# A transformer step's feed-forward: seven block products for eight in its first map, and its hidden tiles in four groups

## The diff under test

A pair's first map is a 2 × 2 block product: weights in blocks A11, A12 (gate tile, first and second half of the input channels), A21, A22 (linear tile), activations in blocks B11, B12, B21, B22 (halves of the channels by halves of the tokens). It is made by Winograd's form of Strassen's scheme: seven block products of 4 × 3 = 12 matmuls of 320 columns, where the plain form has eight. The factors of some products are sums of blocks: S1 = A21 + A22, S2 = S1 − A11, S3 = A11 − A21, S4 = A12 − S2, up to signs, are made on VectorE for each pair, the four sums of activations once per layer; the sums are split into high and low parts like any other factor. The products, each in one PSUM bank, are added up by VectorE into the four output blocks. The first two pairs of each layer are made plainly, since the activations' sums are made meanwhile.

The hidden tiles come in four groups of 6, 6, 5 and 5; `G` holds one group, and after each group the output map runs with that group's share, its 8 tiles added to `x`. Weights land in four rows `ws`, their split parts in slots `GA`, `GB`, `GC`, `G3`, which also serve `w_o` and the output map. The sums for the next layer's modulation move from the first map to the output maps of the first layer.

```diff
+GROUPS = (6, 6, 5, 5)
+NG = len(GROUPS)
+G0 = [sum(GROUPS[:g]) for g in range(NG + 1)]
...
+PLAIN = 2
+FAST = G0[NG] - PLAIN
...
+B11, B21, B22, B12, B_T1, B_T2, B_T3 = range(7)
+B_T4 = B12
+PLACE = ((B11, B12), (B21, B22))
+T_ORDER = (B_T1, B_T3, B_T2, B_T4)
+GA, GB, GC, G3 = range(4)
...
+        slot = [at(o, f"slot{n}", [P, 2, w], F32R) for n, (o, w) in
+                enumerate(((ga_, 2 * HW), (gb_, 2 * HW), (gc_, 2 * HW), (g3_, HW)))]
+        short = [{n: at(o, f"short{i}_{n}", [P, 2, n * P], F32R) for n in set(GROUPS)}
+                 for i, o in enumerate((ga_, gb_, gc_))]
...
+        BANK = {1: 0, 2: 1, 6: 2, 7: 3, 5: 4, 3: 2, 4: 1}
+        OUT_BANKS = ((0, 4), (2, 3))
+        spare = ps[:, 5:6, :]
+        def product_bank(n):
+            return ps[:, BANK[n], 0:TH]
+        def two_products(n, m):
+            return ps[:, BANK[n]:BANK[m] + 1, 0:TH]
...
+            def seventh(n, w, q, form):
+                for k in range(HK):
+                    for i, (wi, ai) in enumerate(((0, 0), (0, 1), (1, 0))):
+                        at_ = q * HW + k * P
+                        mm = pe.matmul(product_bank(n), slot[w][:, wi, at_:at_ + P], HF[:, form, ai, k, :],
+                                       start=k == 0 and i == 0, stop=k == HK - 1 and i == 2)
+                mm.then_inc(prod[n], 1)
+            def pair(l, g, i):
+                n = fast(l, g, i)
+                first, top = i == fast_pairs(g)[0], n == l * FAST
+                def forms(j):
+                    if top:
+                        pe.wait_ge(t_lo, 4 * l + j)
+                def p1():
+                    pe.wait_ge(f_lo[GA], n + 1)
+                    if not first:
+                        pe.wait_ge(p1_copied, n)
+                    elif g == 0:
+                        pe.wait_ge(pl_a, (l + 1) * PLAIN)
+                    else:
+                        pe.wait_ge(x_made, x_done(l, g - 1, KD - 2))
+                    seventh(1, GA, 0, B11)
+                def p2():
+                    pe.wait_ge(f_lo[GC], n + 1)
+                    if not top:
+                        pe.wait_ge(c21_made, n)
+                    seventh(2, GC, 1, B21)
+                def p6():
+                    pe.wait_ge(f_lo[GB], n + 1)
+                    if not first:
+                        pe.wait_ge(c12_made, n)
+                    elif g == 0:
+                        pe.wait_ge(pl_b, (l + 1) * PLAIN)
+                    else:
+                        pe.wait_ge(x_made, x_done(l, g - 1, KD - 1))
+                    forms(3)
+                    seventh(6, GB, 0, B_T2)
+                def p5():
+                    if not first:
+                        pe.wait_ge(u3_made, n)
+                    forms(1)
+                    seventh(5, GA, 1, B_T1)
+                p1()
+                if first:
+                    p5()
+                    p6()
+                    p2()
+                else:
+                    p2()
+                    p6()
+                    p5()
+                seventh(7, GC, 0, B_T3)
+                pe.wait_ge(u2_made, n + 1)
+                seventh(3, GB, 1, B22)
+                pe.wait_ge(f_lo[G3], n + 1)
+                forms(4)
+                seventh(4, G3, 0, B_T4)
...
+            def outward(l, g, before={}):
+                n, last = GROUPS[g], fast(l, g, GROUPS[g] - 1)
+                def steps(c, kk):
+                    w = short[OUT_SLOT[c % 3]][n]
+                    for k in kk:
+                        if c == 0:
+                            pe.wait_ge(split, hidden_at(l, g, k))
+                        for i, (wi, ai) in enumerate(((0, 0), (0, 1), (1, 0))):
+                            for h in range(2):
+                                mm = pe.matmul(ps[:, OUT_BANKS[c % 2][h], 0:TH], w[:, wi, k * P:(k + 1) * P],
+                                               hidden_tile(k)[:, ai, h * TH:(h + 1) * TH],
+                                               start=k == 0 and i == 0, stop=k == n - 1 and i == 2)
+                    if k == n - 1:
+                        mm.then_inc(o_done, 1)
+                pe.wait_ge(o_lo, out_item(l, g, 0) + 1)
+                pe.wait_ge(p1_copied, last + 1)
+                pe.wait_ge(u3_made, last + 1)
+                steps(0, range(n - 1))
+                pe.wait_ge(o_lo, out_item(l, g, 1) + 1)
+                pe.wait_ge(c12_made, last + 1)
+                pe.wait_ge(c21_made, last + 1)
+                steps(1, range(2))
+                steps(0, [n - 1])
+                steps(1, range(2, n))
+                for c in range(2, KD):
+                    if c in before:
+                        before[c]()
+                    pe.wait_ge(o_lo, out_item(l, g, c) + 1)
+                    pe.wait_ge(x_made, x_done(l, g, c - 2))
+                    steps(c, range(n))
             def fill(l, p, place):
...
+                plain_pairs(l)
+                turn_group(late + AG_L, MODS_LATE)
+                next_group = rounds_next(l) // 2
+                for g in range(NG):
+                    for i in fast_pairs(g):
+                        if l + 1 < L and g == NG - 1 and i == 1:
+                            sum_group(spare, HALF0 // 4 + AG_E, acc2)
+                        if l + 1 < L and g == NG - 1 and i == 3:
+                            pe.wait_ge(mod_out, AG_L * (l + 1))
...
+            def pair_act(l, g, i):
+                pairs = fast_pairs(g)
+                if i != pairs[0]:
+                    gated(l, g, i - 1)
+                elif g:
+                    gc_hi(l, g, i)
+                g3_hi(l, g, i)
+                p1_copy(l, g, i)
+                if i != pairs[0]:
+                    hidden_hi(l, g, i - 1)
+                if i != pairs[-1]:
+                    ga_hi(l, g, i + 1)
+                    gc_hi(l, g, i + 1)
+                    gb_hi(l, g, i + 1)
+                else:
+                    out_hi(l, g, 0)
+                    out_hi(l, g, 1)
             def jobs_hi(l, jobs):
...
+            def low(w, n, landed):
+                ve.wait_ge(f_hi[w], n + 1)
+                hi, lo = [slot[w][:, i, :] if w == G3 else slot[w][:, i, :].rearrange("p (a k) -> p a k", a=2) for i in range(2)]
+                ve.tensor_tensor(lo, landed, hi.bitcast(F32), ALU.subtract).then_inc(f_lo[w], 1)
...
+            def sums_first(l, g, i):
+                n, q = fast(l, g, i), parity(g, i)
+                if n:
+                    ve.wait_ge(f_lo[GC], n)
+                for h in range(2):
+                    r, fills = FILLS["f", l, G0[g] + i, h]
+                    ve.wait_ge(ld_row[r], 16 * fills)
+                a21 = a_part(q, 2).rearrange("p (o k) -> p o k", o=1).to_broadcast([P, 2, HW])
+                ve.tensor_tensor(s3_s1(q), a11_a22(q), a21, ALU.add).then_inc(s_made, 1)
+            def sums_second(l, g, i):
+                n, q = fast(l, g, i), parity(g, i)
+                ve.wait_ge(s_made, 3 * n + 1)
+                if n:
+                    ve.wait_ge(f_lo[GB], n)
+                ve.tensor_tensor(s2_s4[:, 0, :], a_part(q, 2), a_part(q, 0), ALU.add).then_inc(s_made, 1)
+            def sums_third(l, g, i):
+                n, q = fast(l, g, i), parity(g, i)
+                ve.wait_ge(s_made, 3 * n + 2)
+                ve.tensor_tensor(s2_s4[:, 1, :], s2_s4[:, 0, :], a_part(q, 1), ALU.add).then_inc(s_made, 1)
...
+            def with_p1(l, g, i):
+                n, k = fast(l, g, i), (G0[g] + i) % 2
+                ve.wait_ge(p1_copied, n + 1)
+                ve.wait_ge(prod[2], n + 1)
+                ve.wait_ge(prod[6], n + 1)
+                ve.tensor_tensor(side[k], two_products(2, 6), broadcast(hid[k][:, 0, :]), ALU.add).then_inc(u2_made, 1)
+            def with_u2(l, g, i):
+                n, k = fast(l, g, i), (G0[g] + i) % 2
+                ve.wait_ge(prod[7], n + 1)
+                ve.wait_ge(prod[5], n + 1)
+                ve.wait_ge(u2_made, n + 1)
+                ve.tensor_tensor(hid[k], two_products(7, 5), broadcast(side[k][:, 1, :]), ALU.add).then_inc(u3_made, 1)
+            def with_w(l, g, i):
+                n, k = fast(l, g, i), (G0[g] + i) % 2
+                ve.wait_ge(prod[3], n + 1)
+                ve.wait_ge(u3_made, n + 1)
+                far = 3 if k == 0 else 59
+                ve.tensor_tensor(two[k][:, 1:far + 1:far - 1, :], two_products(3, 7), broadcast(hid[k][:, 1, :]), ALU.add)\
+                    .then_inc(c12_made, 1)
+            def with_u3(l, g, i):
+                n, k = fast(l, g, i), (G0[g] + i) % 2
+                ve.wait_ge(prod[4], n + 1)
+                ve.wait_ge(u3_made, n + 1)
+                ve.tensor_tensor(hid[k][:, 0, :], product_bank(4), hid[k][:, 0, :], ALU.add).then_inc(c21_made, 1)
+            def gate_product(l, g, i):
+                n, k = fast(l, g, i), (G0[g] + i) % 2
+                ve.wait_ge(silu_made, n + 1)
+                ve.wait_ge(c21_made, n + 1)
```

(244 more changed lines are left out.)

543 lines of the change are left out of this document (370 added, 173 removed).

## What the kernel has to compute

```python
x = x + g1 * (jnp.sum(gates * up, axis=2) @ w_o)
h2 = rmsnorm(x, norm2_g) * (1.0 + sc2) + sh2
a, b = jnp.split(h2 @ w_ffn_in, 2, axis=-1)          # 1024 -> 2 x 2816: the first map
return x + g2 * ((jax.nn.silu(a) * b) @ w_ffn_out)   # 2816 -> 1024: the output map
```

## Where the time went without the edit

| what | value |
|---|---|
| time, median of 3 runs | 2256.74 us (2254.01 to 2258.25) |
| span of the profiled execution | 2254.6 us |
| TensorE matmul busy (PE) | 2187.5 us, 97% of the span |
| TensorE weight load busy (PEld, overlaps PE) | 2065.9 us, 92% |
| VectorE busy (DVE) | 1068.8 us, 47% |
| ScalarE busy (ACT) | 694.9 us, 31% |
| DMA, mean rate over the span | 101 GB/s |

### Profiler output for the unedited kernel

The page is one execution under the profiler, slowest core; times in us unless marked ns, Lnnn a source line. Parts: engine busy times, 40 slices in busy tenths (PEclk is TensorE's granted clock), DMA queues, the critical chain, the costliest instruction groups (busy, mean ns, idle before and its releaser), DMA issues. The chain is left out here.

```text
span 2254.6 us, 36583 instructions
## 1 busy us (share of the span) xinstructions
PE 2187.5 (97%) x15289; PEld 2065.9 (92%) x15289; DVE 1068.8 (47%) x1832; ACT 694.9 (31%) x1058; POOL 0.2 (0%) x4
## 2 busy tenths in 40 slices
PE   8999999999999999999999999999999999999998
PEld 7988888889989899999989888888899899999997
DVE  5755655664455532223357265556644522322233
ACT  4223444443232221122232244444422322212221
POOL 0000000000000000000000000000000000000000
PEclk9999999999999999999999999999999999999998
DMA  6742411113324322122346234111133122212221
GB/s 255 280 148 96 128 52 48 56 48 117 136 70 158 121 82 80 58 74 83 140 145 228 85 106 117 45 58 59 48 113 140 57 75 74 93 56 75 74 79 70
DMA packets 70277, 227.24 MB, mean 101 GB/s; under 512 B 6800, under 2 KB 14608, under 8 KB 70032
## 3 DMA queue, kind: packets, MB, share of 16 engines
q1 hardware_dynamic: 70160, 225.59, 29.8%
HBM read 217.57 MB, written 6.55 MB: 99 GB/s over the span
## 5 line engine op out<-in xcount | busy, mean ns | idle before, releaser
L659 PE MATMUL lp<-H,wr 128*128 128x320 f32 x8928 | 1371.5, 311 | 16.8 <-DVE wr L1399 7.4
L659 PEld LDWEIGHTS lp<-H,wr 128*128 128x128 f32 x8928 | 1315.7, 188 | 47.0 <-issue 33.6
L1399 DVE TENSOR_TENSOR wr<-wst,wr 128x1024 fp32r<-128x1024 f32 (+2 forms) x232 | 317.9, 1370 | 323.8 <-ACT wr L1105 322.7
L1105 ACT ACTIVATE wr<-wst 128x1024 fp32r<-128x1024 f32 (+2 forms) x232 | 271.9, 1172 | 486.2 <-PE lp L659 415.1
L659 PE MATMUL lp<-G,wr 128*128 128x320 f32 x2112 | 311.1, 309 | 1.1 <-DVE wr L1399 1.1
L659 PEld LDWEIGHTS lp<-G,wr 128*128 128x128 f32 x2112 | 309.9, 188 | 2.2 <-issue 2.2
L659 PE MATMUL lp<-BR,wr 128*128 128x320 f32 x960 | 163.3, 316 | 8.5 <-DVE wr L1399 6.6
L1419 DVE SCALAR_TENSOR_TENSOR x<-lp,mod,x 128x128 f32 (+1 forms) x144 | 54.5, 434 | 230.2 <-PE lp L659 230.2
L659 PEld LDWEIGHTS lp<-BR,wr 128*128 128x128 f32 x960 | 145.5, 190 | 15.9 <-issue 11.6
L1601 DVE SCALAR_TENSOR_TENSOR acc<-sm,cds,acc 128x1024 f32<-128x1024 f32 x98 | 119.6, 1279 | 16.5 <-DMA sm<-adb 16.4
L1757 DVE TENSOR_TENSOR tmp<-lp,tmp 128x640 f32<-128x640 f32 x44 | 36.3, 824 | 166.5 <-PE lp L659 166.5
(11 more groups left out here) (166 smaller groups left out, 1255.4 us busy)
## 6 DMA issues: line engine op xcount, KB each, us to landing
wst<-wff SPq DMA_DIRECT2D x88, 512.0 KB, 3.6
wst<-wgu SPq DMA_DIRECT2D x64, 640.0 KB, 3.9
sm<-adb SPq DMA_DIRECT2D x28, 1024.0 KB, 6.6
wst<-win SPq DMA_DIRECT2D x24, 512.0 KB, 4.3
wst<-wfa SPq DMA_DIRECT2D x16, 768.0 KB, 4.2
bt<-bias SPq DMA_DIRECT2D x32, 320.0 KB, 3.2
wst<-wfb SPq DMA_DIRECT2D x16, 640.0 KB, 3.9
adae<-adb SPq DMA_DIRECT2D x8, 1024.0 KB, 15.5
```

The source lines that it names most:

```text
L659: mm = pe.matmul(out[:, h, 0:TH], w[wi], act[:, ai, k, h * TH:(h + 1) * TH], start=first and i == 0, stop=last and i == 2)
L1105: act.activation(high, landed, ACT.Copy).then_inc(w_hi[s], 1)
L1399: ve.tensor_tensor(low, landed, high, ALU.subtract).then_inc(w_lo[s], 1)
```

## Forecast, written ahead of the run

The prediction took TensorE's matmuls to bound the feed-forward, VectorE staying just under: 70 us for 480 matmuls less 10 us for seams and early sums gives 60 us off, so 2196 us, 2183 to 2222 us 8 times in 10.

## On the chip

The kernel now needs 3.5% less time.

The changed kernel takes 2178.36 us (median of 4 runs, 2176.8 to 2181.31) against 2256.68 us: 78.3 us less, a ratio of 0.9652 with a 95% interval of 0.9639 to 0.9666. The prediction was 2196 us with a range from 2183 us, so it gained more than the range allowed.

What follows compares the result with a forecast made beforehand.

Steps and rivals of the forecast that it cites:

- 480 × 146 ns = 70 us: First maps of both layers: 12 of 96 matmuls fewer in 20 pairs per layer, 146 ns each, gain 70 us.
- I take 10 us off the gain: Feed-forward: seams between first and output map, plus sums before the first fast pair, cut the gain from 70 to 60 us.
- 11.7 us of a pair's 12.3 us: Fast pair: added VectorE operations, summed by width, take 11.7 us against TensorE's 12.3 us, so VectorE runs at 95%.
- 0 to 0.4 us lost in a pair: Fast pair: VectorE, in fixed order behind the products, stays just under TensorE, losing 0 to 0.4 us a pair.
- half a microsecond: Seams between first map and output map: they grow from about 8 to 16, at some 0.5 us each.
- TensorE's full load from windows of layer two: Feed-forward: TensorE busy every microsecond at full clock in both windows; 140 us hold 957 matmuls, 146 ns each.
- The way to the other side: Fast pairs: TensorE and VectorE wait in turn, 15 us for 14.05; with seams about 2305 us; slower given 0.06.

## Review

### Why the prediction was right in its mechanism and wrong in its range

**Main cause.** TensorE's matmul count sets the time of the feed-forward, before and after. Seven products for eight in 40 pairs take 480 matmuls of 320 columns away, and these are worth 70 of the 78.3 us: with one product of each of these pairs made twice, and all else as in the change, the kernel took 2249.04 us in place of 2178.36, so 70.7 us for 480 matmuls. The prediction had 480 × 146 ns = 70 us; this step was right.

**The step that failed: "I take 10 us off the gain".** The prediction put VectorE at 11.7 us of a pair's 12.3 us, expected 0 to 0.4 us lost in a pair and some half a microsecond, for which it named no row, at each seam between a first map and an output map (16 where there had been 8), and subtracted 10 us for these and the sums before the first fast pair. Measured, that term is nothing: layer two got shorter by 35.4 us, where its 240 matmuls are worth 35.1. The waits of TensorE among the pairs of seven products and at the seams come to one of 0.7 us in layer one, and none is shown in layer two.

**Why VectorE had more reserve than counted.** The 11.7 us were a sum of durations in the profile (11.6 by the prediction's own figures, 11.5 by the durations in the changed kernel's trace), and back-to-back operations overlap in it. In the changed kernel's trace an operation of 640 elements lasts 0.82 us, but the next begins 0.73 to 0.74 us after its start; one of 1024 lasts 1.22 us and frees the engine after 1.13 us; 512 and 320 elements take 0.60 and 0.41 us from start to start. Four of 1024, five of 640, three of 512 and one of 320 then make 4 × 1.135 + 5 × 0.735 + 3 × 0.60 + 0.41 = 10.4 us, not 11.7. Two experiments bear that out. With two more additions of 640 elements in each of the 40 pairs the kernel took 2178.79 us, as without them; by the sum of durations it would have been 2219 us. With three it took 2189.54 us, 11.2 us more, and a pair took 12.62 us, VectorE without a pause: 10.4 us for its own work and 2.2 for the three. So VectorE's share of a pair is 10.4 / 12.3 = 85%, and the reserve is 1.9 us.

The Trainium skill, page "Perfetto Trace Analysis", section "Optimizing Scalar/DVE Operations", says the same: a fixed cost of about 60 ns per VectorE operation on SBUF is engine time, while the latency seen in a profile is about twice that cost, since the acknowledgement of the write overlaps with the next instruction. The trace agrees: 0.08 to 0.09 us of each duration lie behind the next operation's start, and by the growth from 512 to 1024 elements the fixed part is about 0.07 us from start to start (0.60 and 1.135 us) and about 0.15 us of the duration (0.684 and 1.220 us). For operations that read PSUM the section gives about 125 ns; here those of 640 elements that read PSUM were followed after 0.73 to 0.74 us too, like those on SBUF, so this trace does not show that difference.

**The term that was left out: 8 us in layer one.** The prediction read TensorE's full load from windows of layer two and took layer one to be alike. It was not. In layer one of the kernel before, VectorE stood 12.06 us until TensorE had summed the first round of the next layer's modulation, which TensorE had in its order behind the sixth pair; the weight part that the seventh pair needed came behind that stand, TensorE was idle for 5.2 us, and its first 18 matmuls behind that ran at a granted clock of 0.50, the lower level of 1.2 GHz, which cost 2.1 us more. The change moves VectorE's part of these sums to the output maps and so removes the stand as a by-product. That this accounts for the 8 us is shown from two sides. The kernel before, with nothing but that sum put one pair earlier, took 2247.67 us (9.4 us less, interval 6.1 to 12.2), and its feed-forward of layer one took 482.5 us in place of 490.1. The changed kernel with one product of each pair made twice, so with the matmul count of before, took 482.0 us for it. Between 482.5 and 482.0 us, and 476.1 us for layer two's in both, nothing is left that four groups in place of two, the weight rows and the slots, taken together, gave or cost; singly they were not tried.

**The way to the other side** was that TensorE and VectorE wait for each other in turn until a pair takes 15 us, about 2305 us in all. It did not happen: by the code, the order of the products leaves each addition on VectorE at least one product's time ahead of the bank's next use, and TensorE's busy time fills the windows in fast pairs (72.00 of 72 us). That the order of the products is what does it is argued and was not tried.

**In sum:** −70.7 us for the matmuls and about −8 us for the removed stand make −78.7 us, and −78.3 were measured; that they agree to 0.4 us is luck, since executions of the changed kernel differ by up to 4.5 us. The error of 18 us is 10 for a loss that did not come and 8 for a wait that was not looked for. The two errors have the same sign: with nothing taken off, the prediction would have been 2187 us, still within its range, and it is the wait left out in layer one that carried the time below 2183 us.

### What to carry to other kernels

Where one engine sets the time and another is to take over work, count the second engine from start to start of back-to-back operations, not by their durations: here that was 10.4 against 11.7 us in a pair of 12.3, a reserve of 1.9 us and not of 0.6. Trading matmuls for additions on the less busy engine paid in full here, where its sum stayed under the first engine's, and one addition too many showed at once: of three added, two cost nothing and the third, of 0.735 us, 0.30 us a pair. Read the limit from every stage that the change touches, not from the cleanest one, since a wait that the change happens to remove counts too; such a wait can often be had alone, as here by one line that moved a sum ahead by one pair.

### What the hardware showed beyond that

One stand of TensorE cost more than its length. With the modulation's sum put one pair earlier in the kernel before, the feed-forward of layer one lost 5.4 us of idle time, and 2.2 us of busy time besides, for the same 3296 instructions. Of these 2.2 us, 2.1 lie right behind the stand: TensorE had stood 5.2 us, the granted clock fell to 0.50 meanwhile, and the next 18 matmuls took 4.73 us, 263 ns each, where 146 ns is the rate at the full clock.

A TensorE that is busy nearly all the time can still be held up. With three more additions in each pair, so that VectorE set its length, a window of the pairs reads:

```profile
1870.00:1930.00 60.00, 59.52 (x400) 58.35 (x399) 59.17 (x76) 26.01 (x34) 0.00 (x0) 1.00 0.22 73
```

TensorE shows 59.52 of 60 us busy, at the full clock, but 400 matmuls are worth 58.5 us at 146.3 ns; of the 1.5 us lost only 0.5 show as idle time. That TensorE sets the time is told by its busy time through the count of matmuls (here 148.8 ns, against 146 in the change), not by its busy share.
